# The RWKV scan of a two-layer hybrid block: state carried by one product per chunk

**Profile.** The page is one execution under the profiler, slowest core; times in us unless marked ns, Lnnn a source line. Parts: engine busy times, 40 slices in busy tenths (PEclk is TensorE's granted clock), DMA queues, the critical chain, the costliest instruction groups (busy, mean ns, idle before and its releaser), DMA issues. The chain is left out here.

```text
span 2557.8 us, 46604 instructions
## 1 busy us (share of the span) xinstructions
PE 2464.9 (96%) x20844; PEld 1474.8 (58%) x20844; DVE 789.4 (31%) x1651; ACT 566.1 (22%) x1231; POOL 235.4 (9%) x249
## 2 busy tenths in 40 slices
PE   6999999999999999999999999999999999998998
PEld 3544654455555554444444445566467667787887
DVE  2452324253444422120100003431555455421101
ACT  3253323122222211020000002441332323111100
POOL 0010000122222200000000000000022223100000
PEclk9999999999999999999999999999999999999999
DMA  7101111224241333222222224112122111245443
GB/s 284 55 17 67 49 58 49 91 79 138 68 141 68 134 134 135 78 99 74 74 82 74 74 81 149 55 66 85 46 77 77 43 60 60 76 145 176 155 150 107
DMA packets 64390, 238.81 MB, mean 93 GB/s; under 512 B 7008, under 2 KB 8048, under 8 KB 63424
## 3 DMA queue, kind: packets, MB, share of 16 engines
q1 hardware_dynamic: 61824, 220.23, 25.3%
q0 software_dynamic: 2368, 15.61, 1.6%
HBM read 234.76 MB, written 1.05 MB: 92 GB/s over the span
## 5 line engine op out<-in xcount | busy, mean ns | idle before, releaser
L420 PE MATMUL psum<-normed,panel_ring 128*128 128x512 f32 (+1 forms) x3136 | 1156.0, 515 | 2.7 <-ACT normed L651 1.8
L420 PEld LDWEIGHTS psum<-normed,panel_ring 128*128 128x128 f32 x3136 | 576.4, 191 | 424.7 <-issue 372.6
L420 PE MATMUL psum<-arena,panel_ring 128*128 128x512 f32 (+1 forms) x1792 | 603.1, 490 | 1.8 <-ACT arena L1138 1.8
L420 PE MATMUL psum<-arena 64*64 64x64 f32 (+4 forms) x12696 | 509.0, 248 | 31.0 <-DVE arena L1663 13.5
L420 PEld LDWEIGHTS psum<-arena 64*64 64x64 f32 (+2 forms) x12696 | 336.4, 138 | 299.5 <-issue 209.2
L420 PEld LDWEIGHTS psum<-arena,panel_ring 128*128 128x128 f32 x1792 | 333.6, 190 | 225.9 <-issue 201.3
L718 DVE TENSOR_REDUCE softmax_stats<-psum 128x1 f32<-128x512 f32 (+1 forms) x144 | 83.7, 600 | 176.9 <-PE psum L420 175.6
L743 ACT ACTIVATE arena<-psum,softmax_stats 128x512 f32<-128x512 f32 (+1 forms) x144 | 87.7, 612 | 211.4 <-PE psum L701 102.7
L1887 DVE TENSOR_TENSOR arena<-arena 128x512 f32<-128x512 f32 (+1 forms) x64 | 35.8, 559 | 305.5 <-ACT arena L1874 305.5
L1763 DVE SCALAR_TENSOR_TENSOR arena<-psum,modulation,arena 128x256 f32<-128x256 f32 x24 | 10.9, 481 | 313.9 <-PE psum L420 313.9
L1874 ACT ACTIVATE arena<-psum 128x512 f32<-128x512 f32 (+1 forms) x64 | 31.4, 490 | 303.5 <-PE psum L420 303.5
(11 more groups left out here) (163 smaller groups left out, 1380.7 us busy)
## 6 DMA issues: line engine op xcount, KB each, us to landing
panel_ring<-panels SPq DMA_DIRECT2D x398, 512.0 KB, 3.3
arena<-panels SPq DMA_DIRECT2D x16, 512.0 KB, 14.7
arena<-small_b POOLq DMA_DIRECT2D x2, 2176.0 KB, 9.1
arena<-bias_d POOLq DMA_DIRECT2D x2, 2048.0 KB, 9.2
arena<-x_t SPq DMA_DIRECT2D x2, 1024.0 KB, 7.2
arena<-x_t POOLq DMA_DIRECT2D x1, 2048.0 KB, 15.6
arena<-const_r POOLq DMA_DIRECT2D x2, 800.0 KB, 6.5
arena<-small_c POOLq DMA_DIRECT2D x2, 768.0 KB, 4.6
```

The costliest lines, as they stand in the source:

```text
L420: return nc.tensor.matmul(out, lhsT, rhs, start=start, stop=stop, skip_group_check=check)
```

**Starting point.**

| what | value |
|---|---|
| time, median of 3 | 2559.95 us (2558.43 to 2560.94) |
| profiled execution: own time, span | 2559.66 us, 2557.8 us |
| granted TensorE clock | 0.987 of full |
| PE busy | 2464.9 us, 96% |
| DVE / ACT / POOL busy | 789.4 / 566.1 / 235.4 us |
| pair stretches, layer 0 / layer 1 (first raw step seen) | from 542 us / from 1898 us |

**Computes.**

```python
def _wkv_scan(r, w, k, v, kk, a, s0, reverse):
    def step(S, inp):
        r_t, w_t, k_t, v_t, kk_t, a_t = inp
        sa = jnp.einsum('bhvk,bhk->bhv', S, kk_t)
        S = (S * w_t[:, :, None, :] - sa[..., None] * (kk_t * a_t)[:, :, None, :]
             + v_t[..., None] * k_t[:, :, None, :])
        return S, jnp.einsum('bhvk,bhk->bhv', S, r_t)
...
        yc, s_ctx = _wkv_scan(rc, wc[d], ksc[d], vc, kkc, ac[d], s0, rev)
        yl, _ = _wkv_scan(rl, wl[d], ksl[d], vl, kkl, al[d], s_ctx, rev)
```

**Patch.** The scan is written as S' = decay * ((I + G) S) + H per chunk. A (the keys turned to token order) and W (masked values product) are formed at levels 3 and 4 of the inverse; after the last level, three join steps form X[A W] = P, U, then G and Q from P, and H from the values and U. Seven scan steps follow, each with one product for the state and, where y is due, one for y. The core has 24 ticks in place of 38, with the same filling in all; the next pair's preparation goes two steps per tick from tick 16 on. GpSimd's state decay goes away. Buffers are reused for the new operands.

```diff
-PREP, RAW, LEVEL_STEPS, SCAN, CLOSE = 17, 4, 2 * (LEVELS - 1), 3 * NCH, 8
-CORE_FILL = [2] * RAW + [2] * LEVEL_STEPS + [2] * SCAN
+PREP, RAW, LEVEL_STEPS, JOIN, SCAN, CLOSE = 17, 4, 2 * (LEVELS - 1), 3, NCH - 1, 8
+CORE_FILL = [2] * (RAW + LEVEL_STEPS + JOIN + SCAN)
...
+        aw, pu, gq, hs, states = halves(bk), halves(Le), m13, kt, X
...
+                if j == 3:
+                    if out_done.at(0) > 0:
+                        e.wait_ge(out_done.h, out_done.at(0))
+                    for c in range(NCH):
+                        for d, hd in units:
+                            if c != order[d][0]:
+                                p = mm(psum[tside(d, hd), 4 + d, token(c)], ar[half[hd], d, c, 0, :], eye[half[hd]], True, True)
+                    p.then_inc(at_full.h, 1)
+                if j == 4:
+                    e.wait_ge(at_copied.h, at_copied.at(1))
+                    e.wait_ge(masked.h, masked.at(2))
+                    for c in range(NCH):
+                        for d, hd in units:
+                            t = tside(d, hd)
+                            p = mm(psum[t, 4 + d, token(c)], m13[t, d, c, 0, :], vt[t, d, c, :], True, True)
+                    p.then_inc(w_full.h, 1)
+                if j == 5:
+                    e.wait_ge(w_copied.h, w_copied.at(1))
+                    for n, c in enumerate(y_chunks):
+                        for d, hd in units:
+                            t = tside(d, hd)
+                            mm(yb[d][half[hd], token(c)], vt[t, d, c, :], m13[t, d, c, 1, :], n == 0, False, check=True)
...
+            for n in range(2):
+                for j in range(4):
+                    c = 4 * n + j
                     for d, hd in units:
+                        t, skip = tside(d, hd), CHUNK * (c == order[d][0])
+                        p = mm(psum[t, 2 * n + d, j * P + skip:(j + 1) * P], X[t, d, c, :], both_parts(aw[t, d, c])[:, skip:], True, True)
+                p.then_inc(pu_full.h, 1)
+            yield
+            for n in range(2):
+                e.wait_ge(pu_copied.h, pu_copied.at(n + 1))
...
+                        used = slice(CHUNK * (c == order[d][-1]), P if with_y(c) else CHUNK)
+                        if c != order[d][0]:
+                            p = mm(psum[half[hd], 2 * n + d, j * P + used.start:j * P + used.stop], pu[t, d, c, 0, :],
+                                   both_parts(bm[t, d, c])[:, used], True, True)
+                p.then_inc(gq_full.h, 1)
+            yield
+            e.wait_ge(gq_ready.h, gq_ready.at(1))
+            for c in y_chunks:
                 for d, hd in units:
                     t = tside(d, hd)
+                    mm(yb[d][half[hd], token(c)], pu[t, d, c, 1, :], m4[t, d, c, :], False, False, check=True)
+            for n, (src, right) in enumerate(((kt, vt), (bt, pu[:, :, :, 1, :]))):
...
+                            p = mm(psum[half[hd], d, token(c)], src[t, d, c, :], right[t, d, c, :], n == 0 and c == 0, n == 1, check=True)
+            p.then_inc(h_full.h, 1)
+            yield
+            e.wait_ge(h_ready.h, h_ready.at(1))
+            e.wait_ge(gq_ready.h, gq_ready.at(2))
+            for i in range(1, NCH):
+                now = lambda d: states[:, d, i, :] if i > 1 else hs[:, d, order[d][0], :]
+                if i > 1:
+                    e.wait_ge(s_ready.h, s_ready.at(i - 1))
                 if i < NCH - 1:
                     for d, hd in units:
+                        p = mm(psum[half[hd], i % 2, d * CHUNK:(d + 1) * CHUNK], gq[half[hd], d, order[d][i], 0, :], now(d)[half[hd]], True, True)
                     p.then_inc(s_full.h, 1)
                 if with_y(order[0][i]):
                     for d, hd in units:
+                        c = order[d][i]
+                        p = mm(yb[0][half[hd], token(c)], now(d)[half[hd]], gq[half[hd], d, c, 1, :], False, False, check=True)
...
+                if j in (3, 4):
+                    full, copied = ((at_full, at_copied), (w_full, w_copied))[j - 3]
+                    e.wait_ge(full.h, full.at(1))
+                    for d in range(2):
+                        p = nc.scalar.activation(aw[:, d, :, j - 3, :], chunked(psum[:, 4 + d, :]), ACT.Copy)
+                    p.then_inc(copied.h, 1)
...
+                    for d in range(2):
+                        p = nc.vector.scalar_tensor_tensor(states[:, d, i + 1, :], psum[:, i % 2, d * CHUNK:(d + 1) * CHUNK],
+                                                           dcol_i[:, i, d:d + 1], hs[:, d, order[d][i], :], ALU.mult, ALU.add)
...
-                if p < PAIRS - 1 and tick > RAW + LEVEL_STEPS:
+                if p < PAIRS - 1 and tick > RAW + LEVEL_STEPS + 1:
                     while projected[p + 1].placed < projected[p + 1].steps:
                         fill(others, 1)
-                    place(pairs[p + 1][0], 1)
+                    place(pairs[p + 1][0], 2 if tick < len(CORE_FILL) - 1 else PREP)
```

More of the change, by code:

```diff
@@ L1250, in stage_pair @@
     def stage_pair(l, ft, at, z, lora, n_z, lora_ready, attended=None):
-        kk, rs, lw, L, e2, ka, be = (at["p_" + n] for n in ("kk", "rs", "lw", "L", "e2", "ka", "be"))
+        kk, rs, lw, Le, bk = (at["p_" + n] for n in ("kk", "rs", "lw", "Le", "bk"))
+        L, e2, be, ka = Le[:, 0:2, :], Le[:, 2:4, :], bk[:, 0:2, :], bk[:, 2:4, :]
         ar, kssum, cols = at[f"p_ar{ft % 2}"], at["p_kssum"][:, ft % 2, :], at["p_cols"][:, ft % 2, :]
-        X, m13, m4, vt, bt, kt = (at["p_" + n] for n in ("X", "m13", "m4", "vt", "bt", "kt"))
-        zs, sa, state, kept_state = (at["p_" + n] for n in ("zs", "sa", "state", "kept_state"))
+        X, m13, bm, vt, kt = (at["p_" + n] for n in ("X", "m13", "bm", "vt", "kt"))
+        bt, m4 = bm[:, :, :, 0, :], bm[:, :, :, 1, :]
+        halves = lambda a: a.rearrange("p a t -> p (a t)").rearrange("p (d c a t) -> p d c a t", d=2, c=NCH, a=2)
+        aw, pu, gq, hs, states = halves(bk), halves(Le), m13, kt, X
+        both_parts = lambda a: a.rearrange("p a t -> p (a t)")
         consts, small = at["c_consts"], at["c_small"]
@@ L1303, in stage_pair @@
             ("b_copied", LEVELS - 1), ("x_ready", LEVELS)))
[L1304 to L1307, removed]
+        at_full, at_copied, w_full, w_copied, pu_full, pu_copied, gq_full, gq_ready, h_full, h_ready = (sem("p_join_" + n, t) for n, t in (
+            ("at_full", 1), ("at_copied", 1), ("w_full", 1), ("w_copied", 1), ("pu_full", 2), ("pu_copied", 2),
+            ("gq_full", 2), ("gq_ready", 2), ("h_full", 1), ("h_ready", 1)))
+        s_full, s_ready, y_full, y_copied = (sem("p_scan_" + n, t) for n, t in (
+            ("s_full", NCH - 2), ("s_ready", NCH - 2), ("y_full", 1), ("y_copied", 1)))
+        y_sum = sem("p_y_sum", 1)
         s_mean, s_gate, s_cent, s_ysq, s_var, s_std, s_ginv, s_gbc, s_bon, s_bsum, s_ev, out_done = (sem("p_out_" + n, 1) for n in (
@@ L1337, in prep_pe @@
             e.wait_ge(s_sq.h, s_sq.at(1))
+            if gq_ready.at(0) > 0:
+                e.wait_ge(gq_ready.h, gq_ready.at(0))
             head_sums(3, rs, T).then_inc(s_sum.h, 1)
@@ L1362, in prep_act @@
                 e.wait_ge(out_done.h, out_done.at(-1))
-            if z_full.at(1 - NCH) > 0:
-                e.wait_ge(z_full.h, z_full.at(1 - NCH))
+            if pu_full.at(0) > 0:
+                e.wait_ge(pu_full.h, pu_full.at(0))
             nc.scalar.activation(rs, k, ACT.Square, scale=col("k_k", ft)).then_inc(s_sq.h, 1)
@@ L1413, in prep_dve @@
             yield
+            if h_full.at(0) > 0:
+                e.wait_ge(h_full.h, h_full.at(0))
             for d in range(2):
@@ L1503, in core_pe @@
             yield
+            y_chunks = [c for c in range(NCH) if with_y(c)]
+            yb = (psum[:, 4, :], psum[:, 5, :])
             for j in range(1, LEVELS):
@@ L1523, in core_pe @@
                 yield
-            e.wait_ge(masked.h, masked.at(2))
             e.wait_ge(x_ready.h, x_ready.at(LEVELS))
[L1527 to L1541, removed]
-                    for d, hd in units:
[L1543 to L1552, removed]
-                    for d, hd in units:
[L1554 to L1567, removed]
@@ new lines, in core_pe @@
+            for n, (src, right) in enumerate(((kt, vt), (bt, pu[:, :, :, 1, :]))):
+                for c in range(NCH):
+                    for d, hd in units:
+                        t = tside(d, hd)
+                        if c != order[d][-1]:
+                            p = mm(psum[half[hd], d, token(c)], src[t, d, c, :], right[t, d, c, :], n == 0 and c == 0, n == 1, check=True)
[3 more added lines that the diff above has]
+            e.wait_ge(gq_ready.h, gq_ready.at(2))
@@ L1578, in core_pe @@
+            for i in range(1, NCH):
+                now = lambda d: states[:, d, i, :] if i > 1 else hs[:, d, order[d][0], :]
+                if i > 1:
+                    e.wait_ge(s_ready.h, s_ready.at(i - 1))
                 if i < NCH - 1:
                     for d, hd in units:
```

(71 more changed lines are left out.)

**Forecast.** TensorE was taken to bound the scan stretches. Some 8 us from products, 10 us and a few more from idle time, less 5 us of new waits, sum to about 16 us off 2559.95: 2544 us, range 2530 to 2557.

**Outcome.** The edit hardly moved the run time (-0.16%).

| | before | after |
|---|---|---|
| time, median of 20 runs each | 2559.37 us | 2554.87 us |
| ratio after / before, 95% interval | | 0.9984 (0.9976 to 0.9992) |
| span of the profiled execution | 2557.8 us | 2554.7 us |
| granted TensorE clock | 0.987 | 0.989 |
| records of 64x64 products, all sizes | 12696 | 13528 |

What follows compares the result with a forecast made beforehand.

Steps and rivals of the forecast that it cites:

- TensorE bounds the stretch, so its queue decides.: In the scan stretches, other stages' products fill gaps, so time moves by TensorE's queue changes plus the idle time left.
- All small products cost 33 ns per 64 columns; the added ones and the fewer groups come to 8 us less.: Small products per pair: 240 become 292 and 196 become 248, mostly in long blocks; gain some 8 us over eight pairs.
- The price of a short group is all that a group costs.: Scan groups priced at 0.46 us for 8 products, 0.68 for 14, 0.80 for 10, less a modelled 0.07 us tail each.
- Two thirds of the 15.7 us of idle time on the inverse's transposes and copies go.: TensorE's waits on the inverse's transposes and predicated copies, 13.5 and 2.2 us: 10 us go through 1.6 times the cover.
- 5 us of new waits from the pressed preparation and the join.: Next pair's preparation, pressed into eight steps ending right before use, and the join's new round trips add 5 us of waits.

**Why the prediction was wrong.**

It forecast 2544 us with a range of 2530 to 2557, and 0.82 for a gain over 0.2%. The measured 2554.87 us lies in the range, but the gain is 0.16% (0.9984 of before, 0.9976 to 0.9992), about 4 us where 16 were forecast. The main cause: the products that the change puts into the join (the three steps after the inverse) and the scan run on two of TensorE's four 64x64 quadrants, at about half the rate at which the prediction priced them. With them spread over four quadrants, the kernel took 2529.2 us, 26 us less.

- *TensorE bounds the stretch, so its queue decides.* This held in the main: it is 96% busy before and after. Where moved products shortened its 64x64 groups by 19.4 us, the time fell by 20; a further 9.9 us brought 6.
- *All small products cost 33 ns per 64 columns; the added ones and the fewer groups come to 8 us less.* This is the step that failed. The price was read from long blocks whose products alternate over four quadrants, and that of a scan group from a group with crossing products (they read one half of the partitions and write the other). Both were carried over to products whose operands and output lie in the same half. X times [A W] took 3.44 us a pair and not 1.9; W 1.87 and not 1.0 (2.94 less the 1.07 of the level's own products); a scan group of 8 products 0.61 and not 0.39. The 64x64 groups grew by 15.1 us (267.2 to 282.3) instead of shrinking by 8. With the join's diagonal products moved to four quadrants, and otherwise only a copy scaled by zero, the kernel took 2535.1 us, 20 us less; with the scan's moved too, 2529.2 us. The same treatment of the kernel before brought 8 us by the medians (2548.6 us) and some 14 at like granted clock.
- The Trainium skill, "TensorEngine Tiling (Array Packing)", section Tiling Modes, lists four tiles in the 64x64 mode that run independently, and under Tile-to-Partition Mapping each belongs to one half of the input's and one half of the output's partitions. The runs agree: the same 32 products took 3.44 us on two of these tiles and 1.81 us on four.
- *The price of a short group is all that a group costs.* It is only half. Coming back from a group also costs the next rows some 0.18 us (four records of 256 columns 1.06 us, six 1.50). With 112 groups fewer the other stages' rows took 20.2 us less, a gain the prediction put at nothing. Six groups more per pair, with the same products, cost 13 us in all, 7.9 of them in those rows. The Trainium skill, "TensorEngine Tiling (Array Packing)", says under Key Properties that a change of tiling mode drains TensorE, which fits; no run here separates the drain from other causes.
- *Two thirds of the 15.7 us of idle time on the inverse's transposes and copies go.* They fell to 6.8, so this held nearly.
- *5 us of new waits from the pressed preparation and the join.* The size is too small, and the place was wrong. The handover between pairs shows 0.4 us. But TensorE's wait for the scan's state update is new (5.0 us), and its waits for the copied modulation rows and those with no releaser shown grew by 3.5 and 5.3 us. Idle time in the stretches went up by 4.8 us instead of down by some 8.

Against the forecast, then, the small products cost 23 us more, the other rows 20 us less and idle time some 13 us more, and the 16 us were gone: the stretches with pairs kept their length (763.2 and 763.0 us). That the time still lies in the range is luck, since two misses of 23 and 20 us nearly cancel.

What stays open: where the measured 4 us come from. They are not in the stretches, and at a granted clock of 0.989 the kernel before took 2553.8 to 2556.0 us (three runs) and the changed one 2548.7 to 2557.7 (six), so a difference in clock is not excluded as all of it. Open too is whether operands can be laid out so that the join crosses the quadrants with true values; the runs that moved the products left the join's or the scan's values out.

**What to carry to other kernels.**

When small products are packed into one array, write down for each the half it reads and the half it writes, and count the products on the busiest of the four quadrants. A group that stays on the diagonal runs at about half the rate of one spread over all four, and a price read from the one does not hold for the other. Count groups as well as products: each switch between 64x64 groups and full-width work cost some 0.3 us here, half of it in the rows that follow. And price the terms of both signs before trusting a small sum.

**What the hardware showed that was not expected.**

- A product of 32 columns is no cheaper than one of 64: 32 products of 32 columns took 1.07 us and 64 of 64 columns 2.03, 33 and 32 ns each, both on four quadrants.
- The time of a short group went by the busiest quadrant, not by the number of products. Fourteen products with four on the busiest took 0.61 us, and 0.62 when the same fourteen were placed otherwise with four on the busiest again. Twelve took 0.61 with four there and 0.51 with three. Ten took 0.73 with five and 0.50 with three.
- After an idle gap of 1.57 us in a dense stretch, eight records of 512 columns took 5.33 us in place of 3.63, with a granted clock of 0.83 in that window of 10 us: about as much again as the gap. How long such a dip lasts varies. After a gap of 2.81 us at the same place of the program, the windows of the next 20 us lost 3.4 us in the kernel before, and those of 30 us lost 12.0 with its products spread over four quadrants.
